# Moving the output norm and the recurrent gates of a two-block layer kernel to another order on one core

## The chip, the cores and the metric

The kernel runs on one core of a Trainium2 chip. The metric is the device time of one execution in microseconds; lower is better. Engines are named PE (matrix products), DVE (vector), ACT (scalar), POOL (the general one) and SP (which issues most of the transfers). Each engine works through its own list of instructions in order; semaphores tie the lists together.

## The reference

A first block (a pooling branch and a latent attention branch) is followed by a second block, and only parts of the second block are touched. For 512 tokens of width 1024:

```python
o = diff_attention(q, k, v, lam)
o = rms_norm(o, attn_subln_gain) * (1.0 - lam_init)
attn_d = o.reshape(B, S, 1024) @ w_attn_o
xr = centred_depthwise_conv(lru_x, conv_w, conv_b)
h_fwd, h_bwd = rg_lru(xr, ..., False), rg_lru(xr, ..., True)
lru_d = ((h_fwd + h_bwd) * gelu(lru_g)) @ w_lru_o
g_attn, g_lru = split(sigmoid(gate_pre + b_gates))
x = x + (g_attn * attn_d + g_lru * lru_d) @ w_out
...
# hierarchical_moe: 16 experts, hid = silu(a) * u * weight, then w_down
```

Here rg_lru is a recurrence over the tokens: two sigmoid gates per channel (from block-diagonal products), a = exp(log_a), a factor sqrt(1 - a*a), and a scan forwards or backwards.

## The kernel before

The activations lie transposed, 128 channels on the partitions and 512 tokens in a row; width 1024 is DC = 8 such chunks. A product with a 1024 x 128 strip of weights ("product3") is made of 24 matmuls of 128x128 by 128x512: each fp32 operand is split in an upper part (a copy of ACT to a reduced type, `upper`) and a lower part (a subtraction, `lower`, `weights2_lower`), and three of the four part products are summed. The weights of job i+2 are split while job i+1 runs: `weights2_upper(i + 2)` on ACT waits until PE is done with job i, because two jobs share two buffers; the subtraction follows on DVE, or on POOL for the jobs of `LOW_BY_POOL` (among them all "ya").

The stages around the change, in the order of PE:

- "lg", c = 0 to 7: one product3 per chunk. In between, a small product of ones ("oss", c) sums the squares of the attention output's chunk c over the channels of a head. `LAG` says how many "lg" products go ahead of an "oss": with LAG = 1, oss(c) follows lg(c + 1). ACT evacuates lg(c), splits the weights of lg(c + 2), copies the upper part of a normed chunk (`normed_upper`), takes the root of oss and squares a later chunk. DVE makes the weights' lower part, the reciprocal and the normed chunk ("on"). POOL multiplies the evacuated lg chunk by the inverse norm ("lgs") and makes the lower part of the normed chunk ("onlow", `output_low`). The normed chunks have eight buffers, `o_normed`, in the tile hres.
- Then eight rounds m: two block-diagonal gate products lru(2m) and lru(2m + 1), the gate product ("ga", m) and the attention output product ("ya", m). lru unit u is (direction, chunk), the two directions of chunk m in round m. PE has four accumulators, used in turn, and a product waits for the reader of the fourth product before it. Per unit, ACT takes two tanh ("lru", u), DVE makes z and an input, ACT makes two exp and a tanh, DVE finishes with "lru_f". After odd m, ACT takes the roots of four units, ahead of splitting the weights of ("ya", m + 1). DVE scans the two units of round m - 1 at the end of round m (`lru_scan`). `gate_in` evacuates ga, `gate2` is its tanh on ACT, `weighed` evacuates ya.
- Then the products gl(0), gl(1), yl(0), gl(2), yl(1) and so on, the products "out2", the router and the dispatch of tokens, and 16 experts. Expert weights come as granules of 2 MB (gate, up, down) into five buffers: the three thirds of ring, hres and qk. SP loads buffer 3 (hres, up of expert 1) after the first gather of tokens (`x_in[0]`) has landed. PE runs matmuls of ones (`keep_busy`) ahead of the token transpose `turn_expert(0)`; `gate_of(0)` starts when ACT and DVE have split the transposed tokens (`expert_turned`, `expert_low`). `weights_up(j)` and `weights_low(j)` split half granule j on ACT and DVE.

## Time and profile before

| what | value |
|---|---|
| median of 3 runs | 1838.61 us (1836.52 to 1839.43) |
| the profiled execution, its own time | 1836.52 us |
| its span, first to last instruction | 1834.4 us |
| mean granted TensorE clock | 0.980 |
| PE busy | 1746.6 us, 95% of the span |
| DVE busy | 1198.5 us, 65% |
| ACT busy | 889.4 us, 48% |
| POOL busy | 371.3 us, 20% |

The profile's own time exceeds the span by 2.1 us, the part outside the first and the last instruction. Busy shares are means over stages with different limits, so the stages have to be read one by one: for each, how long PE had nothing to run, and which instruction ended that. A timeline row gives the start and the length in us from the start of the span, the engine, the line of the kernel, the operation, the tile written and the tiles read, the shapes and the count of merged instructions; in brackets stand the idle time ahead of it and what ended it.

### The profile page before, as it was taken

How to read it: one execution, taken by the hardware profiler on the slowest of the kernel's cores; microseconds unless marked ns; L12 is line 12 of the kernel's file. 1: busy time of each engine (PE TensorE's matmuls, PEld its weight loads, DVE VectorE, ACT ScalarE, POOL GpSimd, SP SyncE). 2: the span in 40 equal slices, each digit the busy share in tenths (PEclk: the TensorE clock that was granted, in tenths of full speed). 3: DMA queues.
4: the chain of work that ended last, by engine and by line, in shares of the span. 5: the costliest groups of instructions: out<-in, count | busy, mean ns of one | idle time of the engine just before them, and what ended most of it. 6: DMA issues, size and time to landing. Idle time of an engine off the chain costs nothing.

```text
span 1834.4 us, 25472 instructions
## 1 busy us (share of the span) xinstructions
PE 1746.6 (95%) x10201; PEld 1454.6 (79%) x10201; DVE 1198.5 (65%) x1702; ACT 889.4 (48%) x1426; POOL 371.3 (20%) x244
## 2 busy tenths in 40 slices
PE   8999999999999999999999999989879999999993
PEld 6998788999897677888999676766568877888882
DVE  5566655554476754554874788767674457888886
ACT  5425444233335444234343455466543256778772
POOL 3333222002333322002000574521110020000001
PEclk9999999999999999999999999999989999999997
DMA  6203112223312212322422100212135349999994
GB/s 187 76 24 98 47 47 90 72 70 115 95 58 75 70 47 65 104 70 97 161 93 93 46 24 24 92 46 92 46 107 202 115 150 380 402 401 404 402 391 172
DMA packets 158175, 245.51 MB, mean 134 GB/s; under 512 B 9625, under 2 KB 101050, under 8 KB 158058
## 3 DMA queue, kind: packets, MB, share of 16 engines
q1 hardware_dynamic: 150682, 217.07, 34.2%
q0 software_dynamic: 4464, 16.25, 2.3%
q10 hardware_dynamic: 2912, 10.55, 1.4%
q8 instruction: 82, 1.34, 0.3%
q14 instruction: 35, 0.29, 0.1%
HBM read 225.51 MB, written 18.35 MB: 133 GB/s over the span
## 4 chain that ended last, share of the span: by engine, by line
PE 49%; DVE 7%; ACT 5%; issue 2%; DMA 1%; POOL 0%; POOLq 0%; ACTq 0%; DVEq 0%
PE acc L1398 15%; PE acc L894 10%; PE acc L1138 8%; PE acc L1163 7%; PE acc L1227 2%; PE acc L1241 2%; PE acc L1258 1%; DVE hres L2595 1%; DVE qk L2739 1%; PE acc L1384 1%; PE acc L1249 1%; DVE qk L2737 1%; DVE hres L2717 1%; ACT trig_split L1560 1%; PE acc L1045 0%
## 5 line engine op out<-in xcount | busy, mean ns | idle before, releaser
L894 PE MATMUL acc<-h_split,ring_split 128*128 128x264 f32 (+1 forms) x864 | 269.4, 312 | 0.0
L894 PEld LDWEIGHTS acc<-h_split,ring_split 128*128 128x128 f32 x864 | 162.3, 188 | 9.6
L1163 PE MATMUL acc<-ring_split,h_split 128*128 128x256 f32 x384 | 107.9, 281 | 0.0
L894 PE MATMUL acc<-h_split,qk_split 128*128 128x264 f32 (+1 forms) x288 | 92.6, 322 | 1.3 <-DVE ring_split L2241 1.3
L894 PE MATMUL acc<-ring_split,qk_split 128*128 128x264 f32 (+1 forms) x288 | 92.2, 320 | 0.0
L2241 DVE TENSOR_TENSOR ring_split<-ring,o_split 128x1024 fp32r<-128x1024 f32 (+1 forms) x32 | 44.8, 1415 | 64.2 <-ACT o_split L1560 64.0
L3049 POOL TENSOR_TENSOR latent<-latent 128x528 f32<-128x528 f32 x18 | 26.8, 1490 | 292.7 <-ACT latent L1555 292.4
L2241 DVE TENSOR_TENSOR ring_split<-ring,qk_split 128x1024 fp32r<-128x1024 f32 (+1 forms) x56 | 59.4, 1070 | 34.0 <-ACT qk_split L1560 34.0
L894 PE MATMUL acc<-h_split,krope_split 128*128 128x264 f32 (+1 forms) x240 | 79.4, 331 | 1.9 <-POOL ring_split L3063 1.9
L3063 POOL TENSOR_TENSOR ring_split<-ring,krope_split 128x1024 fp32r<-128x1024 f32 x20 | 48.1, 2407 | 151.0 <-ACT krope_split L1560 151.0
L1398 PE MATMUL acc<-qk_split,krope_split 128*128 128x512 f32 x264 | 78.1, 397 | 0.0
L1138 PE MATMUL acc<-h_split,ring_split 128*128 128x512 f32 x192 | 77.7, 405 | 0.0
L894 PE MATMUL acc<-ring_split,krope_split 128*128 128x264 f32 (+1 forms) x240 | 77.0, 321 | 0.0
L1163 PEld LDWEIGHTS acc<-ring_split,h_split 128*128 128x128 f32 x384 | 72.3, 188 | 0.0
L1560 ACT ACTIVATE qk_split<-ring 128x1024 fp32r<-128x1024 f32 (+2 forms) x60 | 57.5, 966 | 23.4 <-PE acc L894 22.6
L2491 DVE TENSOR_SCALAR latent<-latent,small 128x144 f32<-128x144 f32 (+4 forms) x72 | 66.2, 920 | 2.6
L3197 POOL DMA_INDIRECT latent<-h_rows,rows_of x16 | 18.0, 1126 | 233.7 <-PE acc L1384 216.4
L894 PE MATMUL acc<-upad_split,ring_split 128*128 128x264 f32 (+1 forms) x192 | 61.7, 321 | 0.0
L894 PE MATMUL acc<-work_split,qk_split 128*128 128x264 f32 (+1 forms) x192 | 61.6, 321 | 0.0
L894 PE MATMUL acc<-h_split,o_split 128*128 128x264 f32 (+2 forms) x208 | 61.4, 295 | 0.0
L894 PE MATMUL acc<-ring_split,o_split 128*128 128x264 f32 (+2 forms) x208 | 60.7, 292 | 0.0
L894 PEld LDWEIGHTS acc<-h_split,qk_split 128*128 128x128 f32 x288 | 54.1, 188 | 5.7 <-issue 1.7
(601 smaller groups left out, 5647.0 us busy)
## 6 DMA issues: line engine op xcount, KB each, us to landing
ring<-in_w_in SPq DMA_DIRECT2D x64, 1024.0 KB, 5.3
ring<-in_w_expert_gate SPq DMA_DIRECT2D x10, 2048.0 KB, 13.1
ring<-in_w_expert_up SPq DMA_DIRECT2D x10, 2048.0 KB, 12.8
ring<-in_w_expert_down SPq DMA_DIRECT2D x10, 2048.0 KB, 14.5
ring<-in_w_out SPq DMA_DIRECT2D x12, 1024.0 KB, 5.2
y_rows<-gate ACTq DMA_DIRECT2D x16, 512.0 KB, 6.8
hres<-in_w_expert_up SPq DMA_DIRECT2D x3, 2048.0 KB, 12.3
qk<-in_w_expert_down SPq DMA_DIRECT2D x3, 2048.0 KB, 14.7
```

What stands on the lines that cost most here:

```text
L894: ins = nc.tensor.matmul(to[0:rows_], w[:, k, :], x, start=(k == 0 and i == 0), stop=(k == last and i == 2), skip_group_check=True)
L1138: ins = nc.tensor.matmul(dst[:, 0, :], w[:, k, :], x, start=(k == 0 and i == 0), stop=(k == DC - 1 and i == 2), skip_group_check=True)
L1163: ins = nc.tensor.matmul(dst[:, side, 0:WIDE], x[k][:, rows_], w, start=(k == 0 and part == 0), stop=(k == DC - 1 and part == 2), skip_gro ...
L1227: ins = nc.tensor.matmul(lx_at[-1], w[:, k, :], moved[k], start=x == 0, stop=x == LX_PASSES - 1, skip_group_check=True)
L1241: ins = nc.tensor.matmul(dst[:, c, :], q2[r, hd, i * P:(i + 1) * P], k2[r, hd, :], start=True, stop=True)
L1249: ins = nc.tensor.transpose(dst[:, 0, j * P:(j + 1) * P], probs2[s % 3][0][:, j * P:(j + 1) * P], ident)
L1398: ins = nc.tensor.matmul(dst, x, w, start=start and i == 0, stop=stop and i == 2, skip_group_check=True)
L1560: nc.scalar.activation(dst, src, ACT.Copy).then_inc(act_made, 1)
L2241: made(nc.vector.tensor_tensor(dst, src, up.bitcast(F32), ALU.subtract), label)
L2491: made(ts(probs[s % 3][0:nt, 0:t0 + nt], probs[s % 3][0:nt, 0:t0 + nt], r, None, ALU.mult), ("p", s))
L3049: ins = nc.gpsimd.tensor_tensor(latent[:, 0, :] if c < DC - 1 else sum_sq, latent[:, 0, :], latent[:, c, :], ALU.add)
L3063: nc.gpsimd.tensor_tensor(dst, src, up.bitcast(F32), ALU.subtract).then_inc(pool_made, 1)
```

## The change

LAG becomes 2. The normed chunks no longer have eight buffers but two, tmp[2] and tmp[3], and the lower part moves from POOL to DVE: DVE now makes "on", waits for ACT's upper copy, and makes "onlow" in the same turn of its loop. ACT copies the upper part of chunk i - 2, waits for DVE's "onlow" of that chunk, and then takes the root of oss(i). The units of the recurrence come in groups of four, two chunks forwards and the same two backwards. Round 0 does ga and ya ahead of its two units; in the other rounds ACT and DVE do both units ahead of the gate. ACT splits the weights of ya(m + 1) ahead of the roots of an odd round, and DVE scans all four units at the end of an odd round. In the last one DVE makes the lower weights of gl(1) and yl(0) and evacuates gl(0) after the second scan. At the start of the experts, keep_busy grows from 2 to 4, the load of buffer 3 no longer waits for the gather, and ACT splits half granule 3 after the transposed tokens, while DVE makes its lower part ahead of the tokens' lower part.

```diff
--- before.py
+++ after.py
@@ -345,7 +345,6 @@
         y_low = [zp_split[:, c, 0:S] if c < PG else o_split[:, c - PG, 0:S] for c in range(DC)]
         m2_up = [qk_split[:, c, 0:S] for c in range(DC)]
         on_up, on_low = m2_up, [hres_split[:, c, 0:S] for c in range(DC)]
-        o_normed = [hres[:, c, 0:S] for c in range(DC)]
         m2_low = [work_split[:, c, 0:S] for c in range(DC)]
         logits_row = v[:, 0, :]
         lt_split, ones_split = (vflat[:, D + i * P:D + (i + 1) * P] for i in range(2))
@@ -552,7 +551,7 @@
 
             return {"z": ("zs", x[1]), "gp": ("yp", x[1]), "zm": ("og", x[1]), "gm": ("mg", x[1])}[x[0]]
 
-        LAG = 1
+        LAG = 2
         items2 = [(hd, i) for hd in range(HEADS) for i in range(QT)]
         STEPS2 = len(items2) + 3
 
@@ -565,7 +564,7 @@
             return range(passes_to[step] // LX_PASSES, passes_to[step + 1] // LX_PASSES)
 
 
-        lru_units = [(d, c) for c in range(DC) for d in range(DIRS)]
+        lru_units = [(d, c) for c0 in range(0, DC, 2) for d in range(DIRS) for c in (c0, c0 + 1)]
 
         def unit_tiles(u):
 
@@ -801,7 +800,6 @@
                 elif slot == SLOTS:
                     sp.wait_ge(psum_filled, at(psum_filled, ("x_tok", QT - 1)))
                     sp.wait_ge(dve_made, at(dve_made, ("h3", DC - 1)))
-                    sp.wait_ge(x_in[0], 16)
                 else:
                     sp.wait_ge(h_stored, 16 * QT)
                     sp.wait_ge(x_in[0], 16)
@@ -1290,11 +1288,15 @@
 
 
             for m in range(DC):
-                lru(2 * m)
-                lru(2 * m + 1)
+                if m:
+                    lru(2 * m)
+                    lru(2 * m + 1)
                 product3(("ga", m), dve_evacuated, h2_up, h2_low)
                 product3(("ya", m), dve_evacuated, on_up, on_low,
-                         before=(lambda k: pe.wait_ge(pool_made, at(pool_made, ("onlow", k)))) if m == 0 else None)
+                         before=(lambda k: pe.wait_ge(dve_made, at(dve_made, ("onlow", k)))) if m == 0 else None)
+                if m == 0:
+                    lru(0)
+                    lru(1)
             for x, m in gl_yl:
                 if x == "gl":
                     product3(("gl", m), dve_evacuated, h2_up, h2_low)
@@ -1486,7 +1488,7 @@
                     pe.wait_ge(act_evacuated, at(act_evacuated, ("y", e - 1)))
                 out_of_hidden(e)
 
-            keep_busy(BANK["pick"], 2, const[:, 0:512])
+            keep_busy(BANK["pick"], 4, const[:, 0:512])
             turn_expert(0)
             keep_busy(BANK["pick"], 2, const[:, 0:512])
             gate_of(0)
@@ -1957,7 +1959,7 @@
             def normed_upper(c):
 
                 act.wait_ge(dve_made, at(dve_made, ("on", c)))
-                upper(on_up[c], o_normed[c], ("onup", c))
+                upper(on_up[c], tmp[2 + c % 2], ("onup", c))
 
             for c in range(2):
                 output_squares(c)
@@ -1967,18 +1969,21 @@
                     weights2_upper(job_no2["lg", c] + 2)
                 if c >= LAG:
                     i = c - LAG
-                    if i:
-                        normed_upper(i - 1)
-                    else:
-                        act.wait_ge(x_away, 16)
-                    root2(("oss", i), o_normed[i], P)
+                    if i >= 2:
+                        normed_upper(i - 2)
+                        act.wait_ge(dve_made, at(dve_made, ("onlow", i - 2)))
+                    elif i == 0:
+
+                        act.wait_ge(pool_made, at(pool_made, ("conv", DC - 1)))
+                    root2(("oss", i), tmp[2 + i % 2], P)
                     if i + 2 < DC:
                         output_squares(i + 2)
+            for c in range(DC - 2, DC):
+                normed_upper(c)
             act.wait_ge(act_evacuated, at(act_evacuated, ("lg", DC - 1)))
             for c in range(DC):
                 act.wait_ge(pool_made, at(pool_made, ("lgs", c)))
                 made(nc.scalar.activation(gelu[c], gelu[c], ACT.Gelu_apprx_tanh), ("gelu", c))
-            normed_upper(DC - 1)
 
             def lru_gates(u):
                 d, c = lru_units[u]
@@ -1987,6 +1992,8 @@
 
                 if u:
                     act.wait_ge(dve_made, at(dve_made, ("lru_in", u - 1)))
+                else:
+                    act.wait_ge(dve_made, at(dve_made, ("onlow", DC - 1)))
                 b = V_BA - V_BG + 8 * d + c
                 nc.scalar.activation(tmp[0], acc[:, slot, 0, :], ACT.Tanh, scale=0.5, bias=half_bias[:, b:b + 1])
                 b += V_BI - V_BA
@@ -2010,18 +2017,23 @@
                 upper(y_up[c], gelu[c], ("yup", c))
 
             for m in range(DC):
-                lru_gates(2 * m)
+                if m:
+                    lru_gates(2 * m)
+                    lru_gates(2 * m + 1)
                 gate2(("ga", m), m, m)
                 weights2_upper(job_no2["ga", m] + 2)
-                lru_gates(2 * m + 1)
+                if m == 0:
+                    lru_gates(0)
+                    lru_gates(1)
+                elif m % 2 == 0:
+                    lru_upper(m - 2)
+                    lru_upper(m - 1)
+                weights2_upper(job_no2["ya", m] + 2)
                 if m % 2 == 1:
                     for u in range(4 * (m // 2), 4 * (m // 2) + 4):
                         act.wait_ge(dve_made, at(dve_made, ("lru_f", u)))
                         made(nc.scalar.activation(unit_tiles(u)[2], unit_tiles(u)[2], ACT.Sqrt, scale=0.25),
                              ("lru_m", u))
-                if m >= 2:
-                    lru_upper(m - 2)
-                weights2_upper(job_no2["ya", m] + 2)
             weights2_upper(job_no2["gl", 0] + 2)
             gate2(("gl", 0), DC, DC)
             weights2_upper(job_no2["gl", 1] + 2)
@@ -2140,9 +2152,8 @@
             x_kept_by_token(2)
             x_kept_by_token(3)
             weights_up(2)
-            weights_up(3)
             expert_turned(0)
-            for j in range(4, 6):
+            for j in range(3, 6):
                 weights_up(j)
             expert_turned(1)
             expert_gated(0)
@@ -2592,7 +2603,7 @@
 
             def inverse2(label, tile):
                 dve.wait_ge(act_evacuated, at(act_evacuated, label))
-                chain(nc.vector.reciprocal(tile, tile))
+                chain(nc.vector.reciprocal(tmp[tile], tmp[tile]))
 
             dve.wait_ge(const_loaded, at(const_loaded, "rotary"))
             for x in range(2):
@@ -2710,19 +2721,20 @@
                     weights2_lower(job_no2["lg", c + LAG] + 2)
                 if c < 0:
                     continue
-                inverse2(("oss", c), o_normed[c])
+                inverse2(("oss", c), 2 + c % 2)
                 if c == 0:
                     chain(ts(small[:, 13:14], vec2[:, V_SUB:V_SUB + 1], 1.0 - LAM_INIT, None, ALU.mult))
-                x = o_normed[c]
+                x = tmp[2 + c % 2]
                 made(stt(out=x, in0=q2[:, c, :], scalar=small[:, 13:14], in1=x, op0=ALU.mult, op1=ALU.mult), ("on", c))
+                if c == 0:
+                    dve.wait_ge(x_away, 16)
+                lower(on_low[c], x, on_up[c], ("onlow", c), ("onup", c))
 
             def lru_unit(u):
                 d, c = lru_units[u]
                 dve.wait_ge(act_evacuated, at(act_evacuated, ("lru", u)))
                 if u:
                     dve.wait_ge(act_made, at(act_made, ("lru_t", u - 1)))
-                else:
-                    dve.wait_ge(pool_made, at(pool_made, ("conv", DC - 1)))
                 made(ts(tmp[2], tmp[0], 1.0, decay[:, 5, 8 * d + c:8 * d + c + 1], ALU.add, ALU.mult), ("lru_z", u))
                 made(stt(out=unit_tiles(u)[1], in0=tmp[1], scalar=1.0, in1=lru_x[:, c, 0:S], op0=ALU.add,
                          op1=ALU.mult), ("lru_in", u))
@@ -2739,7 +2751,7 @@
                 made(nc.vector.tensor_tensor_scan(m_[:, back_], a_[:, back_], x_[:, back_], 0.0, ALU.mult,
                                                   ALU.add), ("scan", u))
                 if d:
-                    f_ = unit_tiles(u - 1)[2]
+                    f_ = unit_tiles(u - 2)[2]
                     dve.wait_ge(dve_made, at(dve_made, ("scan", u)))
                     chain(tt(m_, m_, f_, ALU.add))
                     made(tt(gelu[c], gelu[c], m_, ALU.mult), ("lru_y", c))
@@ -2766,21 +2778,25 @@
             for m in range(DC):
                 if m == 0:
                     dve.wait_ge(act_evacuated, at(act_evacuated, ("o2", len(items2) - 1)))
-                lru_unit(2 * m)
+                if m:
+                    lru_unit(2 * m)
+                    lru_unit(2 * m + 1)
                 gate_in(("ga", m), m)
                 weights2_lower(job_no2["ga", m] + 2)
-                lru_unit(2 * m + 1)
                 weighed(("ya", m), ("ga", m), m, merged[:, m, :])
-                if m >= 2:
+                if m == 0:
+                    lru_unit(0)
+                    lru_unit(1)
+                elif m % 2 == 0:
                     lru_lower(m - 2)
-                if m:
-                    lru_scan(2 * m - 2)
-                    lru_scan(2 * m - 1)
-            weights2_lower(job_no2["gl", 1])
-            gate_in(("gl", 0), DC)
-            weights2_lower(job_no2["gl", 0] + 2)
-            lru_scan(2 * DC - 2)
-            lru_scan(2 * DC - 1)
+                    lru_lower(m - 1)
+                if m % 2 == 1:
+                    for u in range(4 * (m // 2), 4 * (m // 2) + 4):
+                        lru_scan(u)
+                        if u == 2 * DC - 3:
+                            weights2_lower(job_no2["gl", 1])
+                            gate_in(("gl", 0), DC)
+                            weights2_lower(job_no2["gl", 0] + 2)
             for c in range(DC - 2, DC):
                 lru_lower(c)
 
@@ -2912,10 +2928,10 @@
                     dve.wait_ge(psum_filled, at(psum_filled, ("y", e - 1)))
                 evacuated(tt(ht_low, acc[:, 3, 0, :], ht_up.bitcast(F32), ALU.subtract), ("ht", e))
 
-            for j in range(3):
+            for j in range(4):
                 weights_low(j)
             expert_low(0)
-            for j in range(3, 6):
+            for j in range(4, 6):
                 weights_low(j)
             expert_low(1)
             expert_hidden(0)
@@ -3153,22 +3169,11 @@
                             chain(nc.gpsimd.tensor_tensor(y, y, z, ALU.add))
                 nc.gpsimd.tensor_tensor(lru_x[:, c, 0:S], y, z, ALU.add).then_inc(pool_made, 1)
                 mark(pool_made, ("conv", c))
-            def output_low(c):
-
-                pool.wait_ge(act_made, at(act_made, ("onup", c)))
-                nc.gpsimd.tensor_tensor(on_low[c], o_normed[c], on_up[c].bitcast(F32), ALU.subtract).then_inc(pool_made, 1)
-                mark(pool_made, ("onlow", c))
-
             for c in range(DC):
                 pool.wait_ge(act_evacuated, at(act_evacuated, ("lg", c)))
                 nc.gpsimd.tensor_tensor(gelu[c], gelu[c], inv2, ALU.mult).then_inc(pool_made, 1)
                 mark(pool_made, ("lgs", c))
-                if c > LAG:
-                    output_low(c - LAG - 1)
-            output_low(DC - 2)
-            weights2_lower(job_no2["ya", 0])
-            output_low(DC - 1)
-            for m in range(1, DC):
+            for m in range(DC):
                 weights2_lower(job_no2["ya", m])
 
             pool.wait_ge(dve_made, at(dve_made, ("lru_y", DC - 1)))
```

## Rows read from the trace of the kernel before

**Rows 1.** Windows by stage: stretch, its length, busy time (count) per engine, clock, DMA.

```profile
1199.40:1237.00 37.60, 32.16 (x114) 22.16 (x112) 20.87 (x21) 24.88 (x41) 8.99 (x6) 0.91 0.16 55
1237.00:1342.90 105.90, 93.94 (x337) 64.67 (x335) 77.76 (x90) 62.30 (x95) 15.37 (x6) 0.95 0.25 80
1342.90:1369.50 26.60, 16.77 (x50) 12.98 (x50) 18.41 (x23) 13.00 (x18) 1.39 (x2) 0.74 0.13 40
...
1518.80:1807.20 288.40, 286.57 (x1336) 234.01 (x1336) 251.90 (x166) 214.47 (x155) 12.22 (x13) 1.00 0.98 378
```

**Rows 2.** Who PE waited for, 1147 to 1370 us: total, times, longest.

```profile
PE acc L1287 <- ACT v L1993: 12.7, 5, 3.7
```

**Rows 3.** Timeline of PE: oss products at the ends of lg(4) and lg(5).

```profile
1178.38 1.02 PE L1123 MATMUL acc<-v,ones 128*128 128x512 f32 x2
...
1184.82 1.02 PE L1123 MATMUL acc<-v,ones 128*128 128x512 f32 x2
```

**Rows 4.** Timeline of ACT after lg(4): upper weights, upper part of a normed chunk.

```profile
1179.08 1.05 ACT L1560 ACTIVATE trig_split<-ring 128x1024 fp32r<-128x1024 f32 x1
...
1181.14 0.63 ACT L1560 ACTIVATE qk_split<-hres 128x512 fp32r<-128x512 f32 x1 [1.02 <-DVE hres L2717]
```

**Rows 5.** Timeline of DVE in the lg stage: lower weights, reciprocal, normed chunk.

```profile
1181.03 1.21 DVE L2241 TENSOR_TENSOR ring_split<-ring,trig_split 128x1024 fp32r<-128x1024 f32 x1
...
1201.65 3.35 DVE L2595 RECIPROCAL hres<-hres 128x512 f32<-128x512 f32 x1 [1.27 <-ACT hres L1859]
1205.04 0.75 DVE L2717 SCALAR_TENSOR_TENSOR hres<-qk,small,hres 128x512 f32<-128x512 f32 x1
```

**Rows 6.** Timeline of ACT: a table load and the first four of eight gelu.

```profile
1207.05 1.28 ACT L1980 ACT_TABLE_LOAD   x1
1208.35 2.19 ACT L1980 ACTIVATE zp<-zp 128x512 f32<-128x512 f32 x4
```

**Rows 7.** Timeline of DVE in round 4: z of a unit, gate_in, lower weights.

```profile
1264.69 0.48 DVE L2726 TENSOR_SCALAR v<-v,decay 128x512 f32<-128x512 f32 x1
...
1267.52 0.68 DVE L2758 TENSOR_TENSOR gate<-acc,inv 128x512 f32<-128x512 f32 x1
...
1269.93 1.23 DVE L2241 TENSOR_TENSOR ring_split<-ring,trig_split 128x1024 fp32r<-128x1024 f32 x1 [1.73 <-ACT trig_split L1560]
```

**Rows 8.** Timeline of DVE: scan multiply beside POOL's subtraction; a forward, a backward scan.

```profile
1295.61 2.89 DVE L2737 TENSOR_TENSOR qk<-qk,upad 128x512 f32<-128x512 f32 x1
...
1354.47 0.69 DVE L2737 TENSOR_TENSOR qk<-qk 128x512 f32<-128x512 f32 x1
...
1356.34 0.67 DVE L2737 TENSOR_TENSOR qk<-qk 128x512 f32<-128x512 f32 x1
...
1359.63 1.22 DVE L2241 TENSOR_TENSOR ring_split<-ring,krope_split 128x1024 fp32r<-128x1024 f32 x1
```

**Rows 9.** Timeline of PE: what runs after idle times of three lengths.

```profile
1271.11 3.68 PE L1287 MATMUL acc<-latent,ring 128*128 128x512 f32 x4 [2.99 <-ACT v L1993]
...
1309.39 1.98 PE L1287 MATMUL acc<-latent,ring 128*128 128x512 f32 x4 [1.28 <-ACT v L1993]
...
1347.84 0.76 PE L1138 MATMUL acc<-h_split,trig_split 128*128 128x512 f32 x1 [4.91 <-DVE ring_split L2241]
```

**Rows 10.** Start of the experts: timeline of SP's queue, PE, ACT and DVE.

```profile
1513.39 0.38 SPq L808 DMA_DIRECT2D hres<-in_w_expert_up  x1
...
1510.95 3.75 PE L856 MATMUL acc<-const,ones 128*128 128x512 f32 x4 [1.86 <-ACT work L2057]
...
1516.20 2.27 PE L856 MATMUL acc<-const,ones 128*128 128x512 f32 x4
1518.83 0.70 PE L1398 MATMUL acc<-h_split,latent_split 128*128 128x512 f32 x2 [0.35 <-issue]
...
1517.36 1.91 ACT L2105 ACTIVATE zp_split<-ring 128x2048 fp32r<-128x2048 f32 x1
...
1518.64 2.28 DVE L2894 TENSOR_TENSOR ring_split<-ring,qk_split 128x2048 fp32r<-128x2048 f32 x1
```

## The prediction

> **What bounds the kernel now.** I read the windows by stage first, to see where PE has nothing to run. In the 288 us of the experts PE is busy for 286.6 us, so nothing there can be won, only lost. From the end of lg to gl(1) it is not: PE lacks 5.4, 12.0 and 9.8 us in the three stretches, and the clock is 0.91, 0.95 and 0.74 [rows 1]. The list of waits of PE names the largest cause: lru waits 12.7 us for ACT's second tanh, which sits behind a gate [rows 2]. PE bounds the rest. Then I read the timelines of PE, ACT, DVE in turn, for the times from which the new order can be walked: a turn of the lg stage is 6.44 us [rows 3], of which the product is about 5.6 and oss the rest; the four passes of an undisturbed lru product take 1.98 us [rows 9].
>
> Idle PE costs twice. After 1.28 us idle the four passes ran in 1.98, after 2.99 us in 3.68, so 1.7 us more at the lower granted clock, 1.2 GHz [rows 9]. After two waits of 4.9 us the price is larger: the stretch of 26.6 us has 9.8 us idle and two products of 5.6, which leaves 5.6, or 2.7 for each wait [rows 1, 9]. I take 2.1 after 3.3 us of idling and 2.6 after 4 to 5.
>
> **1. The lg stage: three new stalls.** "onlow" is now on DVE in the turn that made "on", and waits for ACT's upper copy of that chunk. ACT makes that copy two turns later, after it has evacuated lg(c + 4). DVE stands at this wait, and queued behind it are the lower weights of lg(c + 5). So lg(5), lg(6) and lg(7) cannot start when the product before them ends. From that end E: ACT evacuates and splits until E + 1.75 (1179.08 + 1.05 against 1178.38) [rows 3, 4], copies the upper part until E + 2.3 (0.63) [rows 4], DVE subtracts 0.69 (as long as a multiply of that size [rows 8]) until E + 2.95 and makes the lower weights, 1.21, until E + 4.15 [rows 5]. PE starts at E + 4.2 instead of E + 0.9: 3.3 idle, 2.1 for the clock, three times, 16.2. One oss less lies ahead of the end of lg(7): -0.9. The stage ends 15.3 later. No cover is left: before, the eight buffers let DVE run on.
>
> **2. From the end of lg(7), E7, to the end of ya(1).** Chunks 4 to 7 are normed one after the other, as two buffers allow no more: 3.35 + 0.75 [rows 5] + the copy 0.6 [rows 4] + the subtraction 0.65, with the semaphores 5.45 for each. DVE begins at E7 + 4.15, so the last onlow is ready at E7 + 26.0. PE has meanwhile done ga(0) and most of ya(0), and waits for chunks 6 and 7, some 4 us each; ya(0) ends at E7 + 27.4. ACT's gelu come behind the last upper copy: 1.28 + 2 x 2.19 [rows 6], until E7 + 31; gate, weights of ga(1), two tanh, a table load of 1.28 and the units 0 and 1, 3.4 each, follow until E7 + 40, then the weights of ya(1), and POOL's lower part until E7 + 43.4. PE, with lru 0 to 3 and ga(1) done at 42.2, runs ya(1) until E7 + 49.0. Before this was 1237.0 - (1178.4 + 3 x 6.44) = 39.3 [rows 1, 3]. So +9.7.
>
> **3. Rounds 2 to 7, in pairs.** Let T be the end of ya in an odd round. ACT splits the weights of the next ya (1.05 [rows 4]), loads the table (1.28 [rows 6]) and has the first root at T + 3.0. DVE scans four units. A forward one takes 1.87 (1354.47 to 1356.34), a backward one 3.29 (to 1359.63), together 10.3 [rows 8]. The first multiply meets POOL's subtraction of the weights; the row beside such a one has 2.89 instead of 0.69 [rows 8], and as POOL is two thirds through by then, I add 0.7. The scans end at T + 14.0. Only now does DVE make z of the next unit. From z to the end of the unit is 2.83 (1264.69 to 1267.52), the second unit is 3.4 behind it, and gate_in to the end of the lower weights takes 3.65 (1267.52 to 1271.16) [rows 7]: T + 23.9. PE needs these weights for ga after lru, lru, ga, ya, lru, lru, about T + 19. It idles for 4.9, pays 2.6 for the clock, and runs ga and ya, 11.2: T' = T + 37.7. In the second round of a pair the gate and the weights are done some 2 us ahead of T', so the loop doesn't grow. The 12.7 us of rows 2 are gone, since both units come ahead of the gate, and this wait for the scans has come in their place. Three pairs are 113.1; the first starts 1.4 late, because ACT is behind from part 2; together 114.5 against 105.9 [rows 1]. So +8.6. An undisturbed pair would be 2 x 14.8 = 29.6.
>
> **4. From ya(7) to the end of gl(1).** The weights of gl(0) are ready 2 us ahead, so the first wait of 4.9 [rows 9] is gone: gl(0) ends at T + 5.6. The lower weights of gl(1) come after two scans: 3.0 + 3.75 + 1.2 = T + 8.0. Idle 2.4, clock 1.4, product 5.6: T + 15.0, against 26.6 [rows 1]. So -11.6. The last ylow is ready at T + 18, ahead of the last part of yl(0).
>
> **5. The start of the experts.** keep_busy of 4 has eight passes. At the lower clock one takes 0.9 (3.75 for four), and in the rows the full clock is back about 6 us after 1510.95 [rows 10]; so the eight end at 1517.5, and the transpose at 1518.4 instead of 1516.4. From there it was 2.4 to gate_of(0) at 1518.83. Now DVE's lower part of half granule 3 is queued ahead of the lower part of the tokens, and ACT makes its upper part behind the tokens' upper part: 0.9 for the tokens, 1.91, then DVE 2.28 [rows 10], then 1.2 for the tokens' lower part, 6.4 in all: 1524.8. That is +6.0, with 4.6 idle for PE after its second keep_busy, hence 2.6 for the clock: +8.6. The earlier load of buffer 3 is worth nothing, since PE waits for no load in the whole stretch [rows 1].
>
> Sum: 15.3 + 9.7 + 8.6 - 11.6 + 8.6 = 30.6. The profiled execution took 1836.5, 2.1 below the median of the runs, so 1867.1. DVE's loss of POOL as a helper, the new tmp buffers, the order of the units themselves and the wait on x_away (a transfer issued a stage before) cost nothing apart from this: the named waits cover them, and DVE is free for most of each lg turn.
>
> **A rule against the early load.** The load of buffer 3 was issued at 1513.39, behind the first gather [rows 10]; now it goes out some 4 us earlier, beside it. By bytes and the rate of the expert stretch (2 MB, 378 GB/s [rows 1]) it takes 5.5, so the gather can land up to 5.5 later, at 1518.9, and the transpose, due at 1517.5, would be 1.4 late. The Trainium skill, "DMA: Bandwidth & Descriptors", section "Issuing engines are not separate DMA queues", says that transfers interleave on the same 16 engines whichever engine started them. By that the load delays the gather; without it, the sum has nothing here. No row of before shows the two together.
>
> **Rivals.**
> - A, the clock doesn't fall after idle times of 3 to 5 us. For it: after 1.28 us it did not. Against it: three rows out of three above 2.9 us. Terms: 9.0 + 7.0 + 0.8 - 13.0 + 6.0 = 9.8, so 1846.
> - B, faster. The waits of lru and of gl win and the lg stalls are absent. It is one mechanism: ACT's upper copy must reach DVE ahead of the lg product that it now follows. If the chunks of part 1 and 2 cost nothing (-25.0), the sum is +5.6, and it turns to a gain only if the loop of part 3 also falls below 35.8 a pair; at the undisturbed 29.6 it would be 1837 + 30.6 - 25.0 - 24.3 = 1818. The order of the instructions speaks against it.
> - C, the crossing in part 5 is hidden, because something else holds the first gate product longer: 1867 - 8.6 = 1858.
> - D, the gather is late as above, on top of the forecast: 1869.
> - E, the changed order hides its stalls behind what it wins and nothing is left: 1837.
>
> **Chances and range.** Forecast 0.70, A 0.10, B 0.05, C 0.07, D 0.05, E 0.03. The low end is A. The high end takes 2.7 instead of 2.1 for each lg stall (+1.8), a loop of part 3 that is 2 us longer than walked (+6), and the gather with its whole 5.5: about 1880. 0.2% (3.7 us) is about what a measurement of this kernel can tell from no change. Faster has B, same has E, slower all the rest.
>
> **What would show it.** PE idle for 3.3 us ahead of lg(5), lg(6), lg(7), ended by DVE's lower weights; ya(0) waiting twice for DVE's subtraction, about 4 us each; no wait of lru for ACT above 1.5 us; ahead of ga(3), ga(5), ga(7) nearly 5 us, ended by DVE's lower weights; gl(0) without a wait; the first expert product 8 us later after the keep_busy. The forecast is wrong if the lower weights of lg come in time, if the loop from the scans to the lower weights is much shorter than 24 us, or if the clock stays up.

## The result and the profile after

| | median | range | executions |
|---|---|---|---|
| kernel before | 1839.02 us | 1836.52 to 1840.90 | 4 |
| changed kernel | 1869.18 us | 1867.82 to 1875.74 | 4 |

The change makes the kernel slower: ratio 1.0172, 95% interval 1.0145 to 1.0199. The forecast was 1867.0, within 1845 to 1882; the 30.6 us that it adds up stand against 30.2 between the medians.

The profiled execution of the changed kernel took 1872.98 us, 3.8 above its median, with a span of 1871.2; the one of before took 1836.52 with a span of 1834.4. So the two profiles differ by 36.8 where the medians differ by 30.2. Of the 36.8, 2.6 lie ahead of lg(0), which starts at 1150.48 and not at 1147.88, in code that the change doesn't touch; this start varies between 1147.9 and 1151.5 over all the profiles of this study. Every length below is therefore counted from a start within the same profile.

First the windows by stage of the changed kernel: start and end, length, then busy time and count of PE, PEld, DVE, ACT and POOL, the granted clock, DMA share and GB/s. The stretches are lg, norm to ya(1), rounds 2 to 7, gl, the rest up to keep_busy, the start of the experts, the experts.

```profile
1150.50:1215.80 65.30, 55.50 (x205) 42.19 (x204) 28.43 (x19) 21.83 (x32) 18.44 (x14) 0.90 0.19 62
1215.80:1266.80 51.00, 37.29 (x119) 24.18 (x119) 32.84 (x29) 27.79 (x44) 5.95 (x3) 0.87 0.13 41
1266.80:1381.10 114.30, 96.64 (x337) 67.52 (x335) 79.12 (x99) 69.20 (x104) 15.08 (x6) 0.90 0.23 74
1381.10:1396.70 15.60, 13.22 (x50) 10.23 (x50) 12.84 (x16) 7.60 (x9) 0.00 (x0) 0.89 0.20 68
1396.70:1538.40 141.70, 137.98 (x643) 111.93 (x641) 69.80 (x107) 52.05 (x62) 17.66 (x16) 0.99 0.46 160
1538.40:1553.50 15.10, 8.17 (x21) 3.40 (x21) 6.74 (x5) 8.03 (x5) 2.65 (x2) 0.89 0.98 356
1553.50:1843.50 290.00, 288.16 (x1336) 235.07 (x1336) 249.80 (x165) 212.76 (x154) 12.39 (x13) 0.99 0.94 364
```

Beside [rows 1] the reader sees rounds 2 to 7 grow from 105.9 to 114.3 and the gl stretch shrink from 26.6 to 15.6. The lg stage looked like this in the kernel before:

```profile
1147.90:1197.70 49.80, 49.80 (x207) 38.44 (x207) 38.03 (x20) 24.23 (x36) 26.25 (x19) 1.00 0.26 81
```

It was 49.8 long, with PE busy all the time at clock 1.00, and is now 65.3 with PE busy for 55.5 at 0.90. A stage that was full has become a stage with stalls.

Next the waits of PE in the changed kernel, from 1147 to 1600 us (total, times, longest):

```profile
PE acc L1136 <- DVE ring_split L2252: 25.4, 8, 4.6
PE acc L1136 <- DVE hres_split L2252: 8.2, 2, 4.5
PE acc L1386 <- DMA latent<-h_rows,rows_of: 3.9, 1, 3.9
PE acc L1121 <- ACT v L1957: 4.4, 1, 4.4
PE acc L1285 <- ACT v L2000: 4.4, 3, 2.6
PE acc L1400 <- issue: 3.1, 1, 3.1
```

The 12.7 us of [rows 2], lru waiting for ACT, are 4.4 now. In their place PE waits 25.4 for DVE's lower weights and 8.2 for DVE's lower normed chunks, and two waits at the start of the experts are new. The timeline of PE says where they are (a bracket is the idle time ahead of the row and what ended it):

```profile
1184.45 0.47 PE L1136 MATMUL acc<-h_split,krope_split 128*128 128x512 f32 x1 [3.31 <-DVE ring_split L2252]
1195.92 0.77 PE L1136 MATMUL acc<-h_split,trig_split 128*128 128x512 f32 x1 [3.24 <-DVE ring_split L2252]
1208.64 0.58 PE L1136 MATMUL acc<-h_split,krope_split 128*128 128x512 f32 x1 [3.24 <-DVE ring_split L2252]
...
1222.13 1.73 PE L1121 MATMUL acc<-v,ones 128*128 128x512 f32 x2 [4.40 <-ACT v L1957]
1238.35 0.50 PE L1136 MATMUL acc<-qk_split,krope_split 128*128 128x512 f32 x1 [3.75 <-DVE hres_split L2252]
1243.78 0.79 PE L1136 MATMUL acc<-qk_split,krope_split 128*128 128x512 f32 x1 [4.47 <-DVE hres_split L2252]
...
1330.27 0.77 PE L1136 MATMUL acc<-h_split,trig_split 128*128 128x512 f32 x1 [4.62 <-DVE ring_split L2252]
...
1367.58 0.77 PE L1136 MATMUL acc<-h_split,trig_split 128*128 128x512 f32 x1 [4.62 <-DVE ring_split L2252]
...
1389.46 0.49 PE L1136 MATMUL acc<-h_split,krope_split 128*128 128x512 f32 x1 [2.31 <-DVE ring_split L2252]
...
1538.36 3.67 PE L854 MATMUL acc<-const,ones 128*128 128x512 f32 x8 [1.30 <-ACT work L2069]
1545.89 1.16 PE L1386 MATMUL acc<-const,latent 128*128 128x128 f32 x8 [3.86 <-DMA latent<-h_rows,rows_of]
...
1553.47 1.06 PE L1400 MATMUL acc<-h_split,latent_split 128*128 128x512 f32 x2 [3.07 <-issue]
```

The first three rows are lg(5), lg(6), lg(7); 1222.13 is oss(7); the two with hres_split are chunks 6 and 7 in ya(0); 1330.27 and 1367.58 are ga(5) and ga(7), 37.3 apart; 1389.46 is gl(1), and gl(0) doesn't wait. The cause of the first one is read from ACT and DVE beside each other, after lg(4). ACT, then DVE:

```profile
1180.32 0.60 ACT L1968 ACTIVATE o<-acc 128x512 f32<-128x512 f32 x1 [3.79 <-PE acc L1136]
1180.81 1.05 ACT L1562 ACTIVATE trig_split<-ring 128x1024 fp32r<-128x1024 f32 x1
1181.76 0.62 ACT L1562 ACTIVATE qk_split<-v 128x512 fp32r<-128x512 f32 x1
```

```profile
1182.48 0.69 DVE L2252 TENSOR_TENSOR hres_split<-v,qk_split 128x512 fp32r<-128x512 f32 x1 [6.07 <-ACT qk_split L1562]
1183.09 1.22 DVE L2252 TENSOR_TENSOR ring_split<-ring,krope_split 128x1024 fp32r<-128x1024 f32 x1
...
1218.14 2.70 DVE L2252 TENSOR_TENSOR hres_split<-v,qk_split 128x512 fp32r<-128x512 f32 x1 [5.59 <-ACT qk_split L1562]
```

DVE stands idle for 6.07 us at the subtraction of a normed chunk, and the weights that PE needs are the next instruction behind it: they end at 1184.31, and PE starts at 1184.45. In the kernel before, the lower weights of lg(5) were made while lg(4) ran, which ended at 1178.55; the row at 1181.03 in [rows 5] is that of lg(6):

```profile
1174.59 1.21 DVE L2241 TENSOR_TENSOR ring_split<-ring,krope_split 128x1024 fp32r<-128x1024 f32 x1
```

The row at 1218.14 is the same subtraction for chunk 3, right behind the lg stage, in 2.70 instead of 0.69. POOL's row beside it:

```profile
1217.95 2.35 POOL L3149 TENSOR_TENSOR ring_split<-ring,krope_split 128x1024 fp32r<-128x1024 f32 x1
```

### The profile page after: what moved, and what is told of

Its sections match the earlier page's. It is cut to its first block, busy times and chain, and to the rows that moved or that the text cites. A ratio compares the mean times of both kernels' runs of the same rounds, so it can differ in the third digit from the quotient of the medians.

```text
span 1871.2 us, 25487 instructions
## 1 busy us (share of the span) xinstructions
PE 1761.8 (94%) x10205; PEld 1464.1 (78%) x10205; DVE 1195.4 (64%) x1710; ACT 890.3 (48%) x1426; POOL 359.9 (19%) x236
## 3 DMA queue, kind: packets, MB, share of 16 engines
q1 hardware_dynamic: 150682, 217.07, 33.7%
## 4 chain that ended last, share of the span: by engine, by line
PE 52%; DVE 5%; ACT 3%; issue 1%; DMA 1%; POOL 0%; POOLq 0%; ACTq 0%; DVEq 0%
PE acc L1400 14%; PE acc L1136 12%; PE acc L892 9%; PE acc L1161 7%; PE acc L1225 2%; PE acc L1239 2%; PE acc L1256 1%; PE acc L1386 1%; PE acc L1247 1%; DVE v L2606 1%; DVE ring_split L2252 1%; DMA latent<-h_rows,rows_of 1%; DVE qk L2751 0%; DVE qk L2749 0%; PE acc L1043 0%
## 5 line engine op out<-in xcount | busy, mean ns | idle before, releaser
L3202 POOL DMA_INDIRECT latent<-h_rows,rows_of x16 | 18.2, 1137 | 242.6 <-PE acc L1386 224.9
L1136 PE MATMUL acc<-h_split,trig_split 128*128 128x512 f32 x104 | 48.5, 467 | 16.6 <-DVE ring_split L2252 16.5
## 6 DMA issues: line engine op xcount, KB each, us to landing
ring<-in_w_expert_gate SPq DMA_DIRECT2D x10, 2048.0 KB, 15.3
ring<-in_w_expert_up SPq DMA_DIRECT2D x10, 2048.0 KB, 15.2
hres<-in_w_expert_up SPq DMA_DIRECT2D x3, 2048.0 KB, 15.3
```

Source lines behind the costliest of these rows:

```text
L1136: ins = nc.tensor.matmul(dst[:, 0, :], w[:, k, :], x, start=(k == 0 and i == 0), stop=(k == DC - 1 and i == 2), skip_group_check=True)
```

## The experiments

Run beside the twelve experiments, the kernel before had a median of 1837.5 us (e1 to e4), 1837.7 (e5 to e8) and 1838.0 (e9 to e12).

**The three parts alone.** The change has three parts that touch different stages: the norm (LAG, DVE's onlow, tmp buffers), the order of the recurrence's units, and the experts' start. Each was put alone on the kernel before.

```
e1: LAG = 1 -> 2; onlow from POOL to DVE behind "on"; o_normed -> tmp[2 + c % 2]
e2: lru_units, order of lru, lru_gates, lru_unit, lru_scan as changed
e3: keep_busy 2 -> 4; wait on x_in[0] ahead of buffer 3 taken out; half granule 3: ACT splits it
    behind the tokens, DVE makes its lower part ahead of the tokens' lower part
```

> The kernel before with the norm part alone: LAG 2, two buffers for the normed chunks, lower part on DVE. The theory (DVE stands at ACT's upper copy and holds up the lower weights of lg(5), lg(6), lg(7); then chunks 4 to 7 go one by one, 5.45 us each, and ACT's gelu and first gates wait for the last): 15.6 us in the lg stage, and 11 to 18 us up to the end of ya(1), since in the old order of round 0 the first gates of ACT stand behind everything: 27 to 34 us slower, 1866 to 1873. The rival (the changed kernel's loss lies in the recurrence rounds or is spread over the stages): below 15 us.

Measured 1866.47 (1864.31 to 1868.63), ratio 1.0156 (1.0143 to 1.0169).

> The kernel before with the recurrence part alone: units in fours, gates after both units, roots behind the weights of ya, four scans at the end of an odd round. The theory: rounds 2 to 7 lose 8 us (the wait for the scans takes the place of the waits of lru), the stretch from ya(7) to gl(1) wins 11 us, round 0 and 1 win 0 to 3: 3 to 6 us faster, 1833 to 1836. The rival (grouping the units in fours is the loss): 8 us slower or more, 1847.

Measured 1835.05, ratio 0.9985 (0.9976 to 0.9993).

> The kernel before with the three edits at the start of the experts alone. The theory: the transpose about 4 us late behind the gather, the crossing of the two halves 4 us more and the clock 1.6: 8.9 us slower, 1848, and PE's wait ahead of the first transpose ended by the gather. The rival (the gather is late in the changed kernel because of what ran ahead of it, and the edits cost 4 to 5 us): 1843.

Measured 1848.49, ratio 1.0058 (1.0046 to 1.0070).

All three came out within about 2 us of what was expected: +28.9, -2.5 and +11.0 us. Their sum, 37.4, is more than the 30.2 of the whole. Counted in the profiles from the start of lg(0) to the last product, which leaves the shifting start out, the parts are +27.9, -4.3 and +9.3 (686.8, 654.6 and 668.3 against 658.9), together 32.9, and the whole is +33.7 (692.6). So the totals nearly add up, but stage by stage they don't. From the end of lg(7) to the end of ya(1), e1 loses 16.3 and e2 wins 1.1, together 15.2, where the whole loses 11.7. In e1 two lru products wait there 4.4 and 3.4 for ACT, and in the changed kernel, where lru comes behind ya(0), these waits are gone. From keep_busy to the last product, e1 and e2 win 1.6 and 1.7 and e3 loses 9.3, together 6.0, where the whole loses 8.9. These differences nearly cancel. Nearly the whole loss is the norm's, and the new order of the units is by itself worth a little. In e3 the eight passes of keep_busy took the 6.66 us that the prediction had given them, in the changed kernel 3.67, so that in e3 the transpose waits only 0.59 for the gather:

```profile
1513.83 6.66 PE L855 MATMUL acc<-const,ones 128*128 128x512 f32 x8 [1.84 <-ACT work L2056]
1521.09 1.09 PE L1383 MATMUL acc<-const,latent 128*128 128x128 f32 x8 [0.59 <-DMA latent<-h_rows,rows_of]
```

**e6, DVE makes the weights of lg one turn earlier.** The step "queued behind the wait" says that only the order on DVE matters. So here it makes the lower weights of lg(c + 5) ahead of the subtraction at which it waits.

```
-            for c in range(-LAG, DC):
-                if c + LAG < DC - 1:
-                    weights2_lower(job_no2["lg", c + LAG] + 2)
+            for c in range(-LAG - 1, DC):
+                if c + LAG + 1 < DC - 1:
+                    weights2_lower(job_no2["lg", c + LAG + 1] + 2)
```

> The changed kernel with DVE's lower weights of the lg stage one turn earlier, ahead of the wait for ACT's upper copy; LAG, buffers and all else as in the changed kernel. The theory (the lg stage loses 15.6 us only because these weights are queued behind that wait): the three waits of PE of 3.3 us go, 16 to 18 us faster than the changed kernel, 1851 to 1853. The rival (DVE cannot keep up with two buffers): the waits stay or move, less than 6 us.

Measured 1856.35 (1854.39 to 1859.11), ratio 1.0100 (1.0081 to 1.0118): 12.8 below the changed kernel, where 16 to 18 were expected. The window of the lg stage shows the term itself:

```profile
1148.00:1196.90 48.90, 48.90 (x205) 38.03 (x205) 26.72 (x19) 22.08 (x32) 18.53 (x14) 1.00 0.25 82
```

The stage is 48.9 long and PE never waits. It was 65.3, so the three stalls cost 16.4 in that profile. Behind the stage little comes back: oss(7) waits 5.79 instead of 4.40, as the chain of norms is no shorter, but the stretch to the end of ya(1) is 51.2 and not 51.0. From lg(0) to the last product the profiles differ by 16.5, as expected; the medians differ by less, because the changed kernel's profiled execution lies 3.8 above its median.

The stalls have no fixed price. The same stage, with the same three idle times of 3.3, 3.2 and 3.2, is 63.6 long in e1 and e7, 62.6 in e8, 65.2 in e11 and 65.3 in e10. Without a loss of clock it would be 58.7 (48.9 and 9.8 idle), so the lower clock adds 3.9 to 6.6. One product shows it best. Here are the windows of lg(6) in the changed kernel and of lg(7) in e8, each behind an idle time of 3.24, the first at clock 0.64, the second at 1.00:

```profile
1195.92:1204.38 8.46, 8.46 (x24) 6.65 (x25) 3.86 (x2) 0.00 (x0) 0.00 (x0) 0.64 0.03 9
...
1205.17:1210.84 5.67, 5.67 (x25) 4.59 (x26) 3.87 (x2) 0.00 (x0) 0.00 (x0) 1.00 0.01 3
```

**e9, something for PE to do in the three waits.** The prediction counts each idle time twice: as idle, and with 2.1 us more for the lower granted clock. Here PE runs three matmuls of ones, into a half of the accumulator that nobody reads, ahead of the wait.

```
+                if label in (("lg", 5), ("lg", 6), ("lg", 7)):
+                    keep_busy(dst[:, 1, :], 3, const[:, 0:512])
                 by = pool_made if i in LOW_BY_POOL else dve_made
```

> The changed kernel with three matmuls of ones (six passes, 2.75 us by the keep_busy row of the changed kernel's profile, 8 passes in 3.67) ahead of the wait for the lower weights of lg(5), lg(6) and lg(7), into a half of the accumulator that nobody reads. The wait itself is not shortened. Theory (idle time of PE is paid a second time, in products at the lower granted clock, 1.2 GHz): the three waits shrink from 3.3 us to about 0.6 and lg(5), lg(6), lg(7) run at the full clock; the lg stage goes from 62 to 65 us to 58 to 59.5, the time from 1869 to 1862 to 1866. Rival (the longer products come from something else, such as the port or the order of the operands): the stage keeps its length and the time stays at 1869 within 2. Against both: if the six passes themselves run at 1.2 GHz (5.5 us) PE is late by 2 for each and the time grows by up to 6.

Measured 1865.07 (1863.58 to 1866.01), ratio 1.0147 (1.0132 to 1.0163): 4.1 less than the changed kernel, inside the expected 1862 to 1866. The window is the direct measure:

```profile
1150.60:1209.80 59.20, 57.39 (x223) 41.21 (x222) 28.44 (x19) 21.84 (x32) 18.47 (x14) 1.00 0.22 68
```

59.2 at clock 1.00, against 65.3 at 0.90. The weights arrive no earlier relative to the product before, so the wait is the same; PE is merely not idle in it, and 6.1 us are gone, 2.0 for each stall. That the lower clock is a real second price is shown, and rival A (no such price) falls here. Its size is not one number: against the 62.6 of e8 the same 59.2 wins 3.4, or 1.1 for each stall. The 4.1 of the medians can't be put down to the lg stage alone either, as in the profile of e9 gate_of(0) also comes 1.8 sooner after keep_busy's first pass than in the changed kernel (13.3 against 15.1).

**e7 and e8, the start of the experts.** Two of the three edits were taken out of the changed kernel, one each.

```
e7:                  elif slot == SLOTS:
                         sp.wait_ge(dve_made, at(dve_made, ("h3", DC - 1)))
+                        sp.wait_ge(x_in[0], 16)
e8 (ACT; DVE alike): weights_up(2)
+                    weights_up(3)
                     expert_turned(0)
-                    for j in range(3, 6):
+                    for j in range(4, 6):
```

> The changed kernel with the load of buffer 3 waiting for the first gather again. The theory (the gather lands 4.7 us later because the 2 MB load runs beside it): no wait of PE for the gather above 1 us, 3.9 us less, 1865.3. The rival (the gather is late for its own sake, or the longer keep_busy sets the time): no change, 1869.

> The changed kernel with the order of half granule 3 as before on ACT and DVE. The theory (ACT's copy and DVE's subtraction of half granule 3 lie between the transpose and gate_of(0)): from the transpose to the gate 2.6 instead of 6.4 us, and 1.6 of lower clock less: 5.4 us less, 1863.8. The rival (they lie in the shadow of the gather): no change, 1869.

e7 measured 1867.80 (1866.14 to 1868.54), ratio 1.0158 (1.0140 to 1.0175); e8 1864.12 (1862.88 to 1869.04), ratio 1.0150 (1.0129 to 1.0171). By the medians that is -1.4 and -5.1, with intervals that overlap the changed kernel's; e7 alone is not resolved. The profiles show the steps. In e7 nothing waits for the gather, and in e8 nothing waits ahead of gate_of(0); e7, then e8:

```profile
1536.29 3.67 PE L855 MATMUL acc<-const,ones 128*128 128x512 f32 x8 [1.30 <-ACT work L2070]
...
1547.26 1.19 PE L1401 MATMUL acc<-h_split,latent_split 128*128 128x512 f32 x2 [4.70 <-issue]
```

```profile
1540.98 1.22 PE L1386 MATMUL acc<-const,latent 128*128 128x128 f32 x8 [3.91 <-DMA latent<-h_rows,rows_of]
```

In e7 gate_of(0) comes 11.0 us after the first pass of keep_busy, in the changed kernel 15.1 (1553.47 - 1538.36). In e8 it comes at 1544.63, 3.7 after the start of the transpose, where the changed kernel takes 7.6. So in the profiles each edit costs about 4 us, one between keep_busy and the transpose, one behind the transpose. The rest by which these two profiles are shorter than the changed kernel's is mostly the clock of the lg stage, which neither edit touches.

**e10, keep_busy of 2 again.** If the gather sets the transpose, the four passes more cost nothing.

```
-            keep_busy(BANK["pick"], 4, const[:, 0:512])
+            keep_busy(BANK["pick"], 2, const[:, 0:512])
```

> The changed kernel with keep_busy of 2 ahead of the experts' first transpose, as in the kernel before. Theory now (the gather, beside the early load of buffer 3, sets the transpose, not keep_busy): the transpose still starts about 7.5 us after the first pass, PE idles longer ahead of it, and the time stays at 1869 within 2, or grows a little if the longer idle time lowers the clock. Rival (the step of the prediction: the eight passes of keep_busy set the transpose): the transpose starts 1.9 to 3.3 us earlier, time 1866.

Measured 1874.54 (1873.17 to 1876.25), ratio 1.0203 (1.0189 to 1.0217). The wait, in the profile of e10:

```profile
1545.56 1.97 PE L1386 MATMUL acc<-const,latent 128*128 128x128 f32 x8 [5.50 <-DMA latent<-h_rows,rows_of]
```

The first pass was at 1538.10, so the transpose comes 7.5 after it, as in the changed kernel. The mechanism is as the theory has it, and the rival (the passes set the transpose) is out. The time isn't: 5.4 above the changed kernel's median, where 0 to 2 was expected. From lg(0) to the last product the profiles differ by only 0.4 (692.96 against 692.63), and as whole executions by 1.5 (1874.52 against 1872.98). The rest is that the changed kernel's profiled execution is 3.8 above its median and that of e10 is not; why stays open. At any rate the change from 2 to 4 passes did no harm.

**e11, the roots first.** The prediction says that rounds are set by a loop: end of ya, split of weights, table load, root, scans, units, gate, weights. Here ACT takes the roots ahead of the split (1.05 us).

```
-                weights2_upper(job_no2["ya", m] + 2)
                 if m % 2 == 1:
                     ... (the roots)
+                weights2_upper(job_no2["ya", m] + 2)
```

> The changed kernel with ACT's roots of an odd round ahead of the upper weights of the next ya (1.05 us). Theory (a loop through the scans sets each pair of rounds: end of ya, split, table load, four roots and scans, units, gate, weights of the next ga): each of the three pairs, and the end of the rounds, loses 1.0 from its loop and 0 to 1 from the clock, -3 to -5 us: 1864 to 1866, and the waits ahead of ga(3), ga(5), ga(7), 4.6 in the profile, are 3.6 or less. Rival (the wait ahead of ga is set by ACT's own weights or the gate): no change or slower, 1869 or above, the wait at 4.6.

Measured 1867.37 (1864.56 to 1870.34), ratio 1.0162 (1.0148 to 1.0176). The median is 1.8 lower, less than expected and not resolved. In the profile the pair ga(5) to ga(7) is 36.9 long, not 37.3, the six rounds together are 114.8 and not shorter, and the wait is still 4.62. Two rows of DVE in that pair say why:

```profile
1343.90 1.22 DVE L2751 TENSOR_TENSOR_SCAN qk<-qk 128x512 f32<-128x512 f32 x1
...
1345.75 3.37 DVE L2751 TENSOR_TENSOR_SCAN qk<-qk 128x512 f32<-128x512 f32 x1
```

The scans do begin earlier, 0.6 behind the end of ya(5) and not 3.1. But ACT's split, and with it POOL's subtraction (1345.63, 2.40 long), now falls into the second scan, which takes 3.37 instead of 1.22. So 2.15 of the gain are given back. The start of the scans does move with the roots, and their end only by 0.7 (13.3 behind the end of ya(5), not 13.9); that shortening the loop on ACT helps is not shown. What is left came at gl: its stretch is 11.5 us and not 15.6, of which 1.1 come back up to keep_busy.

**e4, the units ahead of the gate, nothing else.** A try at the gain without the loss. On the kernel before, both units of a round come ahead of the gate on ACT and DVE; the scans stay where they are.

```
                 lru_gates(2 * m)
+                lru_gates(2 * m + 1)
                 gate2(("ga", m), m, m)
                 weights2_upper(job_no2["ga", m] + 2)
-                lru_gates(2 * m + 1)
```

> The kernel before with one thing of the recurrence part: ACT and DVE do both units of a round ahead of its gate; units, roots, scans and PE stay as before. The theory (the 12.7 us of lru waits come from the gate that stood between the two units; the two scans of 5.2 us leave DVE time to have the weights of ga at T + 16 to T + 18.6 after the end of ya, when PE wants them at T + 18.6): rounds of 14.8 us, no wait of lru above 1 us, the waits ahead of gl(0) gone and ahead of gl(1) halved: 25 to 30 us faster, 1809 to 1814. The rival (the chain of DVE and ACT through a round is itself longer than 14.8 us, so the waits only move): at most 8 us faster, 1831.

Measured 1838.05, ratio 1.0001 (0.9992 to 1.0010): nothing, where 25 to 30 us (1809 to 1814) were expected. The waits of PE in e4:

```profile
PE acc L1138 <- DVE ring_split L2241: 26.3, 7, 5.2
...
PE acc L1287 <- ACT v L1993: 0.7, 1, 0.7
```

Of the 12.7 us for ACT 0.7 are left, and 26.3 for DVE have come (9.8 before). DVE has its own loop through a round, with two waits of 1.1 us for ACT in it:

```profile
1257.89 1.23 DVE L2241 TENSOR_TENSOR ring_split<-ring,trig_split 128x1024 fp32r<-128x1024 f32 x1 [1.74 <-ACT trig_split L1560]
...
1269.65 0.69 DVE L2731 SCALAR_TENSOR_TENSOR upad<-upad,v 128x512 f32<-128x512 f32 x1 [1.14 <-ACT v L2000]
...
1273.02 0.69 DVE L2731 SCALAR_TENSOR_TENSOR upad<-upad,v 128x512 f32<-128x512 f32 x1 [1.13 <-ACT v L2000]
...
1276.05 1.23 DVE L2241 TENSOR_TENSOR ring_split<-ring,trig_split 128x1024 fp32r<-128x1024 f32 x1 [1.73 <-ACT trig_split L1560]
```

From one set of weights to the next it takes 18.2 us, and PE's work of a round is 14.8. The rival that named this loop held.

**e5 and e12, the loop filled.** In e5 the waits of DVE get work: in even rounds the scan of an earlier unit goes inside each unit, the lower part of y into the wait of the gate, and the weights of gl(1) come after one scan.

```
-                lru_unit(2 * m)
-                gate_in(("ga", m), m)
-                weights2_lower(job_no2["ga", m] + 2)
-                lru_unit(2 * m + 1)
+                lru_unit(2 * m, 2 * m - 2 if even else None)
+                if m:
+                    lru_unit(2 * m + 1, 2 * m - 1 if even else None)
+                gate_in(("ga", m), m)
+                if m >= 2:
+                    lru_lower(m - 2)
+                weights2_lower(job_no2["ga", m] + 2)
```

> The kernel before with both units of rounds 1 to 7 ahead of the gate, as in e4, and DVE's waits filled: in even rounds the two scans stand inside the units, where DVE waits for ACT, ylow stands in the wait for the gate, ACT's copy for it ahead of the gate, and in round 7 the lower weights of gl(1) come after one scan. The theory from e4 (DVE's own loop of 18.2 us a round, of which 5 us are waits for ACT, is the bound): a pair of rounds falls from 36.4 to 31 to 33, gl(0) and gl(1) start without a wait: 20 to 28 us faster than before, 1810 to 1818. The rival (the loop is bound by ACT, or by POOL's hold on the port, and filling DVE moves nothing): within 5 us of before.

Measured 1815.35 (1814.71 to 1816.72), ratio 0.9873 (0.9854 to 0.9893). It beats both kernels: 22 us below the kernel before, 54 below the changed one. Waits of PE in e5:

```profile
PE acc L1138 <- DVE ring_split L2244: 8.9, 5, 2.7
PE acc L1287 <- ACT v L1993: 3.8, 1, 3.8
...
PE acc L1138 <- issue: 1.7, 1, 1.7
```

In rounds 2 to 7 no wait is above 2.7 now, and they take 97.1 us against 105.9 and 114.3. That is 8.8 of the gain on the kernel before; the larger part, 14.7, stands in the gl stretch, which takes 11.9 us against 26.6. Scans inside units, lower part of y and the weights of gl(1) were not tried one by one, so what each is worth isn't shown. e12 went for the 1.7 in ya(0), with POOL's weights of ya(0) ahead of one of its subtractions:

```
-            output_low(DC - 2)
             weights2_lower(job_no2["ya", 0])
+            output_low(DC - 2)
```

> The kernel before with the filled units (e5_fill, 1815.4), and POOL makes the lower weights of ya(0) ahead of the last but one subtraction of the normed chunks. Theory: the 1.7 us that ya(0) waits (put down to issue) and the 2.3 ahead of it for POOL's weights go or shrink, 1812 to 1815. Rival: the subtraction is late instead and ya(0) waits for it at its sixth chunk, 1815 to 1817.

Measured 1815.80 (1814.74 to 1817.62), ratio 0.9881 (0.9866 to 0.9896): no difference from e5. The 1.7 put down to issue went, 1.1 for POOL's subtraction came and ACT's wait grew from 3.8 to 4.3. The rival held.

## Why the prediction was right, and where it wasn't

Here is each step against the two profiles, counted from PE's rows, so that a length can differ by 0.1 from the windows above.

| step | predicted | in the profiles |
|---|---|---|
| 1. lg stage | +15.3 | +15.6 (49.8 to 65.4) |
| 2. end of lg(7) to end of ya(1) | +9.7 | +11.7 (39.3 to 51.0) |
| 3. rounds 2 to 7 | +8.6 | +8.5 (105.8 to 114.3) |
| 4. ya(7) to end of gl(1) | -11.6 | -10.9 (26.5 to 15.6) |
| 5. from there to the last product | +8.6 | +8.9 (437.9 to 446.8) |

The sum of the right column is 33.8, of the left one 30.6; with the 2.6 ahead of lg(0) and some 0.5 behind the last product the profiles differ by 36.8. So the sum is 3.2 short of what the profiles show. That it comes within 0.4 of the difference of the medians is in part luck: the changed kernel's profiled execution lies 3.8 above its median, that of before 2.5 below. The forecast itself was counted from 1836.5, the profiled execution, and so lies 2.2 below the measured median.

- **Step 1 held, and its mechanism is shown.** Idle 3.3, 3.2 and 3.2, ended by the lower weights behind the blocked subtraction; e6 removes the cause and the whole term, e9 separates its clock part. Its size is luck in part: the prediction took 2.1 for each stall, and the profiles with these stalls show 1.3 to 2.2, with 0 for a single one (lg(7) in e8). The changed kernel's profile is the dearest of them; with the 62.6 of e8 the step would have been +12.8.
- **Step 2 is the term of the sum that was mis-sized: 2.0 too small.** "The copy 0.6 + the subtraction 0.65 ... 5.45 for each" misses that POOL splits the weights of ya(0) just as DVE subtracts chunk 3: 2.70 instead of 0.69, at 1218.14, with POOL's subtraction from 1217.95 to 1220.30. The chunks behind it are late by that: the last onlow is ready 27.9 after the end of lg(7), not 26.0. PE also waits 4.40 ahead of oss(7), a wait that the prediction doesn't name; it adds nothing of its own, as ya(0) waits for chunks 6 and 7 in any case. [Rows 8] had this collision, and step 3 used it; step 2 didn't. The Trainium skill, "SBUF — State Buffer", section "SBUF: two separate sides", says that VectorE and GpSimd share a port under an exclusive lock; the rows agree, 2.70 beside POOL's subtraction and 0.69 without. The two waits in ya(0), about 4, came as 3.75 and 4.47.
- **Step 3 held**: a pair of 37.3 (1330.27 to 1367.58) against 37.7, the wait ahead of ga(5) and ga(7) 4.62 against 4.9. Two things came otherwise: ahead of ga(3) the wait is 3.62, and one lru product in round 3 waits 2.61 for ACT, where no wait above 1.5 was foreseen. e4 shows that DVE's serial work is what limits a round once ACT's wait is gone, and e5 that filling its waits shortens the rounds.
- **Step 4 held**: gl(0) without a wait of note, gl(1) idle for 2.31 against 2.4.
- **Step 5 is right in its sum and wrong in one of its two halves.** The failed step is "so the eight end at 1517.5, and the transpose at 1518.4", together with "the earlier load of buffer 3 is worth nothing". The reason given for the second, that PE waits for no load in [rows 1], can't carry it: that window starts at 1518.80, behind the transpose. The eight passes took 3.67, at 2.4 GHz, and not 6.6, and the transpose waited 3.86 for the gather. The wait for the gather, rival D, had a chance of 5 in 100 as something on top of the forecast; it came in place of the slow passes. The end of the transpose is 3.2 later after the first pass than before (8.7 against 5.5), where 2.0 was predicted, and gate_of(0) 7.2 later, where 6.0 was. The sum holds because the clock took less: the experts behind gate_of(0) are 1.6 longer, not 2.6. e7 shows that the load makes the gather late: with its wait back, the transpose waits for nothing and gate_of(0) is 4.1 earlier. e10 shows that the passes don't. The second half, the tokens' lower part behind half granule 3, came as walked: 6.4 from the end of the transpose to gate_of(0) predicted, 6.4 from 1547.05 to 1553.47 by the profile, and e8 undoes it.

One wait needs care in reading: the 3.07 ahead of gate_of(0) is put down to issue. DVE's row has its true end:

```profile
1549.94 2.29 DVE L2910 TENSOR_TENSOR ring_split<-ring,qk_split 128x2048 fp32r<-128x2048 f32 x1 [7.60 <-ACT qk_split L2117]
1552.15 1.22 DVE L2917 TENSOR_TENSOR latent_split<-acc,latent_split 128x1024 fp32r<-128x1024 f32 x1
```

The lower part of the tokens ends at 1553.37 and the product starts at 1553.47.

The rivals: A fell (e9), B's condition was absent (PE waits for lg's weights), C fell (with the crossing undone in e8 the gate comes 3.9 sooner), D's mechanism came, E fell with the result.

## What to carry to other kernels

When an operation is moved onto an in-order engine, list what is queued behind its wait and who needs that; here one 0.69 us subtraction, put ahead of weights in DVE's queue, cost 16 us in the profile and 13 in the medians, and the same subtraction one place later cost the stage nothing (e6). A wait taken from the bottleneck is worth only the distance to the next loop: add up each helper's own serial work for a round, its waits for other engines included, and give those waits something to do (e4 won nothing; e5, with the same idea, DVE's waits filled and the weights of gl(1) earlier, won 22 us). Where an idle time can't be removed, dummy products in it can keep the clock: for three idle times of 3.3 us in this kernel 3.4 to 6.1 us by the profiles, and 4.1 by the medians (e9).
